# Expert items: the gated tile as 128 rows with one transpose, and index tables over full 128-row tiles

**Profile.** The page is one execution under the profiler, slowest core; times in us unless marked ns, Lnnn a source line. Parts: engine busy times, 40 slices in busy tenths (PEclk is TensorE's granted clock), DMA queues, the critical chain, the costliest instruction groups (busy, mean ns, idle before and its releaser), DMA issues. The chain is left out here.

```text
span 667.8 us, 11401 instructions
## 1 busy us (share of the span) xinstructions
PE 609.0 (91%) x4151; PEld 414.5 (62%) x4151; DVE 274.8 (41%) x827; ACT 144.8 (22%) x325; POOL 117.0 (18%) x175
## 2 busy tenths in 40 slices
PE   8999999997999998599999999887999699999870
PEld 7777787764555555476666766576776456555430
DVE  3121331164443422625775777540105463433224
ACT  4212110170111111312111454421017011111100
POOL 0000000001323232005222322230000123232210
PEclk9999999997999999799999999999999799999965
DMA  8988016088999990899324776789949889999435
GB/s 309 341 301 334 1 44 279 6 337 321 368 410 406 411 379 35 330 387 373 113 78 127 237 251 218 265 283 393 412 191 354 334 304 412 410 411 402 155 121 213
DMA packets 63093, 184.61 MB, mean 276 GB/s; under 512 B 12366, under 2 KB 13056, under 8 KB 59326
## 3 DMA queue, kind: packets, MB, share of 16 engines
q1 hardware_dynamic: 51294, 153.17, 60.6%
q0 software_dynamic: 10400, 26.00, 11.0%
q10 hardware_dynamic: 1344, 4.72, 1.8%
HBM read 178.45 MB, written 13.50 MB: 287 GB/s over the span
## 5 line engine op out<-in xcount | busy, mean ns | idle before, releaser
L1447 PE MATMUL PS<-hT,half_b 128*128 128x288 f32 x384 | 98.1, 411 | 0.4 <-DMA half_b<-in_b_w_o 0.4
L1447 PEld LDWEIGHTS PS<-hT,half_b 128*128 128x128 f32 x384 | 72.0, 191 | 22.2 <-issue 2.2
L634 POOL DMA_INDIRECT zT<-h_rows,where x33 | 34.1, 1033 | 229.1 <-DMA h_rows<-tokbuf 199.4
L1447 PE MATMUL PS<-hT,half_a 128*128 128x288 f32 x256 | 66.4, 412 | 0.0
L639 POOL DMA_INDIRECT y_rows<-zT,where x33 | 33.4, 1012 | 154.0 <-ACT zT L810 148.9
L1447 PEld LDWEIGHTS PS<-hT,half_a 128*128 128x128 f32 x256 | 47.3, 190 | 16.8 <-DVE zT L1293 2.8
L1144 DVE COPY zT<-PS 128x128 f32<-128x128 f32 x33 | 9.6, 292 | 108.2 <-PE PS L1587 102.6
L1576 PE MATMUL PS<-ew_in,zT 128*64 128x256 f32 x416 | 50.2, 396 | 4.3 <-DMA ew_in<-in_moe_w_up 2.9
L1576 PEld LDWEIGHTS PS<-ew_in,zT 128*64 128x64 f32 x416 | 32.8, 143 | 23.2 <-issue 12.8
L810 ACT COPY zT<-PS 128x512 f32<-128x512 f32 x33 | 19.3, 585 | 96.5 <-PE PS L1598 96.5
L1074 DVE TENSOR_SCALAR zT<-lanes,slots 128x128 bf16<-128x128 bf16 (+1 forms) x222 | 38.7, 246 | 1.8 <-DVE slots L1177 1.3
(11 more groups left out here) (332 smaller groups left out, 933.2 us busy)
## 6 DMA issues: line engine op xcount, KB each, us to landing
ew_in<-in_moe_w_gate SPq DMA_DIRECT2D x13, 1024.0 KB, 12.7
ew_in<-in_moe_w_up SPq DMA_DIRECT2D x13, 1024.0 KB, 15.5
ew_down<-in_moe_w_down SPq DMA_DIRECT2D x13, 1024.0 KB, 16.1
half_b<-in_moe_w_gate SPq DMA_DIRECT2D x6, 1024.0 KB
half_b<-in_moe_w_up SPq DMA_DIRECT2D x6, 1024.0 KB
half_b<-in_moe_w_down SPq DMA_DIRECT2D x6, 1024.0 KB, 10.7
half_a<-in_moe_w_gate SPq DMA_DIRECT2D x6, 1024.0 KB, 12.0
half_a<-in_moe_w_up SPq DMA_DIRECT2D x6, 1024.0 KB, 13.7
```

The costliest lines, as they stand in the source:

```text
L634: pool.indirect_dma_start(out=x_slots[:, u, :], out_offset=None, in_=h_dram.rearrange("t (h n) -> (t h) n", h=2), in_offset=bass.IndirectO ...
L1447: mm = pe.matmul(PS[:, bank, 0:T], w[:, k, col:col + P], src[:, k, :], start=(k == 0), stop=(k == KT - 1))
```

**Timings so far.**

| | before |
|---|---|
| median of 3 runs | 668.92 us (668.8 to 670.35) |
| profiled execution, its own time | 669.54 us |
| span of the profiled execution | 667.8 us |
| TensorE (PE) busy | 609.0 us, 91% |
| TensorE weight loads (PEld) busy | 414.5 us, 62% |
| VectorE (DVE) busy | 274.8 us, 41% |
| ScalarE (ACT) busy | 144.8 us, 22% |
| GpSimd (POOL) busy | 117.0 us, 18% |
| expert items run, both layers | 33 |

**Computes.**

```
gates = one_hot(expert) * e_w                 # two experts a token
a = x @ w_gate[e];  b = x @ w_up[e]           # 1024 -> 256 each
hid = silu(a) * b * gates
y = sum over e of hid @ w_down[e]             # 256 -> 1024
```

**Patch.** The gated tile `hid` was 64 rows of 256: one VectorE operation wrote it, and two TensorE transposes of 64 rows turned it. Now it is 128 rows of 128: two VectorE operations, one for each set of every second column, write rows 0 to 63 and rows 64 to 127, and one 128x128 transpose turns it into the same place. The one-hot tiles and the table products of the third token tile (32 tokens) now use all 128 rows; the unused rows hold a slot number that matches no lane, which comes from the value that `place` is filled with at the start.

```diff
--- before.py
+++ after.py
@@ -23,6 +23,7 @@
 GRP = 4
 SLOT = 64
 HALF = 512
+NO_SLOT = -1048576.0
 
 
 def const_columns(T, TSA, TS):
@@ -229,7 +230,7 @@
         x_slotsT = z_flat[:, 1024:2048].rearrange("p (u j h n) -> p u j h n", u=2, j=4, h=2)
         y_slots = z_flat[:, 2048:3072].rearrange("p (u n) -> p u n", u=2)
         silu = z_flat[0:SLOT, 3072:3072 + EF]
-        hid = z_flat[0:SLOT, 3328:3328 + EF]
+        hid = z_flat[:, 3328:3328 + EF // FB]
         hidT = z_flat[:, 3584:3584 + FB * SLOT].rearrange("p (f n) -> p f n", f=FB)
         hots = [z_flat[:, at:at + 3 * P].bitcast(BF16).rearrange("p (c k n) -> p c k n", c=NT, k=2) for at in (3712, 4096)]
         x_scaled = z_flat[:, 0:NT * D].rearrange("p (c n) -> p c n", c=NT)
@@ -610,8 +611,8 @@
         def _(pool):
             for tile, value in ((ones, 1.0), (mean_d, 1.0 / D), (mean_h, 1.0 / P), (eps, EPS), (zero, 0.0)):
                 pool.memset(tile[:, :], value).then_inc(S["fill"], 1)
-            for tile in (lg, place, past_slot):
-                pool.memset(tile[:, :, :], 0.0).then_inc(S["fill"], 1)
+            for tile, value in ((lg, 0.0), (place, NO_SLOT), (past_slot, 0.0)):
+                pool.memset(tile[:, :, :], value).then_inc(S["fill"], 1)
             pool.wait_ge(S["const_in"], 32)
             pool.tensor_copy(lanes[:, :], cst[:, cols["lanes"]]).then_inc(S["fill"], 1)
             pool.tensor_copy(before_half[:, :], before).then_inc(S["fill"], 1)
@@ -1069,9 +1070,9 @@
             def one_hot(l, q):
 
 
-                for c, (_, m) in enumerate(tok):
+                for c in range(NT):
                     for k in range(2):
-                        last = dve.tensor_scalar(hot_of(q)[0:m, c, k, :], lanes[0:m, :], slots[0:m, c, k:k + 1],
+                        last = dve.tensor_scalar(hot_of(q)[:, c, k, :], lanes[:, :], slots[:, c, k:k + 1],
                                                  -float(SLOT * q) if isinstance(q, int) else 0.0, ALU.subtract, ALU.is_equal)
                 last.then_inc(E[l]["hot"], 1)
 
@@ -1135,8 +1136,10 @@
                 def gated(q, r):
                     dve.wait_ge(el["silued"], q + 1)
                     upto(dve, el["ht"], q)
-                    dve.scalar_tensor_tensor(out=hid, in0=PS[SLOT:2 * SLOT, 2 + u_of(q), 0:EF], scalar=found[0:SLOT, r, 2:3],
-                                             in1=silu, op0=ALU.mult, op1=ALU.mult).then_inc(el["hid"], 1)
+                    for f in range(FB):
+                        last = dve.scalar_tensor_tensor(out=hid[f * SLOT:(f + 1) * SLOT, :], in0=PS[SLOT:2 * SLOT, 2 + u_of(q), bass.ds(f, P, FB)],
+                                                        scalar=found[0:SLOT, r, 2:3], in1=silu[:, bass.ds(f, P, FB)], op0=ALU.mult, op1=ALU.mult)
+                    last.then_inc(el["hid"], 1)
 
                 def gated_up(q):
                     dve.wait_ge(el["ht"], q + 1)
@@ -1523,9 +1526,9 @@
                     pe.wait_ge(el["hot"], turn_of(q) + 1)
                     upto(pe, el["idx"], 2 * turn_of(q))
                     w = 9 if whole else 6
-                    for c, (_, m) in enumerate(tok):
+                    for c in range(NT):
                         for k in range(2):
-                            mm = pe.matmul(PS[:, 7, 0:w], hot_of(q)[0:m, c, k, :], marks[0:m, c, k, 0:w],
+                            mm = pe.matmul(PS[:, 7, 0:w], hot_of(q)[:, c, k, :], marks[:, c, k, 0:w],
                                            start=(c == 0 and k == 0), stop=(c == CH and k == 1))
                     mm.then_inc(el["tab"], 1)
 
@@ -1534,9 +1537,9 @@
                     pe.wait_ge(S["marked"], l + 1)
                     pe.wait_ge(el["idx"], 4)
                     for q in range(2):
-                        for c, (_, m) in enumerate(tok):
+                        for c in range(NT):
                             for k in range(2):
-                                mm = pe.matmul(PS[:, 7, 3 * q:3 * q + 3], hots[q][0:m, c, k, :], marks[0:m, c, k, 6:9],
+                                mm = pe.matmul(PS[:, 7, 3 * q:3 * q + 3], hots[q][:, c, k, :], marks[:, c, k, 6:9],
                                                start=(c == 0 and k == 0), stop=(c == CH and k == 1))
                     mm.then_inc(el["tab"], 1)
 
@@ -1583,9 +1586,7 @@
                     upto(pe, el["ht_sb"], q)
                     if not isinstance(q, int):
                         pe.sem_inc(S["held"], 1)
-                    for f in range(FB):
-                        mm = pe.transpose(PS[:, 4, f * SLOT:(f + 1) * SLOT], hid[:, bass.ds(f, P, FB)], ident[0:SLOT, 0:SLOT])
-                    mm.then_inc(el["ht"], 1)
+                    pe.transpose(PS[:, 4, 0:FB * SLOT], hid, ident).then_inc(el["ht"], 1)
 
                 def down(q, w_down, s, landed_down, free):
```

**Estimate beforehand.** The prediction took TensorE to bound the unrolled expert steps. About 0.19 us saved an item in 30 unrolled items is 5.7 us, so 668.9 less 5.7 gives 663.2 us, range 660.8 to 666.6.

**After the run.** The kernel now needs 1.5% less time.

The changed kernel takes 657.92 us (median of 4 runs, 656.22 to 663.24) against 668.86 us before (4 runs, 668.58 to 670.35): 10.9 us less. The ratio is 0.985, with a 95% interval of 0.981 to 0.989. The profiled execution took 657.21 us, with a span of 655.5 us.

A forecast was written before the change was run, and what follows sets the result against it.

The forecast's parts named there:

- TensorE sets the pace: Unrolled expert steps: waits run from one TensorE group to the next, so TensorE time saved shortens the item.
- Layer 0's gain: Time saved in layer 0 should pass through attention, since everything behind it waits for the expert sum; no separate size.
- The full-row tables ... I count nothing for them: Table products on all 128 rows: columns and instructions stay the same in number, so no gain was counted.
- The slot should fall from 0.38 to about 0.17 to 0.20 us: Gated tile, unrolled items: one 128x128 transpose replaces two of 64 rows, saving about 0.19 us an item.
- About 1.1 us of slack: Unrolled items, x_tile's end to the next gate products: this gap takes the 0.28 us of added VectorE work.
- the feared overrun: Half-width VectorE operations add 1.46 us, overrunning the slack by some 0.4 us an item: 681 us; slower given 0.04.
- In the loop ... about cancel: Three loop items, nothing overlapping: some 0.28 us lost in `gated` against some 0.2 us gained in the transposes.

**Why the prediction was half right.**

I predicted 663.2 us, a gain of 5.7; the gain was 10.9. The main cause of the measured outcome is that TensorE paid for changes of array shape between its short groups, that is, whenever the next instruction used another number of rows or columns of its array. Before, an item went from 64 columns to 64 rows, 128 rows, 32 rows, 128 rows and back to 64 columns; after, from 64 columns to 128 and back. Three of five changes are gone in every item with a table, and the shorter groups bring an unrolled item from 6.70 to 6.30 us. That such changes cost time is shown by a kernel with the same instructions as before in an order with two changes more: its item took 6.87 us, and the kernel 672.1 us. Beside that run and the other trials named below, the kernel before took 667.48 us.

- **"TensorE sets the pace" held.** The gain is in the TensorE steps. From the first gated-tile transpose of the unrolled steps to the last, 90.07 us became 85.24 in layer 1 and 84.74 in layer 0. Layer 0's gain passed through attention, as forecast: layer 1's first gated-tile transpose started at 527.27 us and not at 533.09.
- **"The full-row tables ... I count nothing for them" is the step that failed.** I gave the full-row tables no gain because they have as many columns and instructions as before. That is so, but the 32-row products forced two changes of row count in every table. The tables alone took 0.18 us off an item, 4.7 us in 26 steps by that figure, and brought the kernel from 667.48 to 664.02 us, where I had nothing.
- **"The slot should fall from 0.38 to about 0.17 to 0.20 us" had the size nearly right, by luck, and the place wrong.** The slot is the time of the gated tile's transposes in the chain of waits. I had priced one 128x128 transpose at 0.17 us, a quarter of the four row transposes' 0.68; but those 0.68 us hold a change of shape ahead of them too, and a transpose among its like costs 0.11. The slot fell only to 0.26 us. But the table behind it fell by another 0.10, as it no longer follows a 64-row transpose. The gated tile alone took 0.23 us off an item (6.70 to 6.47), where I had 0.19, and brought the kernel from 667.48 to 661.93 us. Of that, 0.11 us is put down to the transpose (a second one added to the changed kernel costs that much) and the remaining 0.12 to the change of shape. This takes a 64-row transpose to cost as much as a 128-row one, which no run tried alone; the two of 64 rows start 0.17 us apart (586.65 and 586.82), the two of 128 rows 0.16 (573.19 and 573.35).
- **"About 1.1 us of slack" held.** The added VectorE work was to fit between the end of x_tile, the operation that prepares the next item's rows, and the next gate products. It grew by 0.24 us an item (0.28 estimated), 0.8 us are left, and in the unrolled steps behind the first gated tile TensorE never waited for it. So the feared overrun, with each half operation taking twice the old 0.48 us, did not come: the two took 0.72 us together. (Its sum should read 1.44 us, 2 x 0.96 - 0.48, and not 1.46.)
- **"In the loop ... about cancel" was near.** I had set the longer VectorE work there against the shorter transposes. From `gated` to the down product the last loop item of layer 1 became 0.12 us longer (1.48 to 1.60); three items make this small.

The two parts add up in the step: 0.18 + 0.23 = 0.41 us, with 0.40 measured together. In the kernels' times they do not quite: 5.6 us with the gated tile alone and 3.5 with the tables alone make 9.0 (rounded), and the whole change gained 10.9. In the profile of the gated tile alone, two steps of layer 1 that waited for a late gather of token rows cost 2.2 us. Thirteen steps a layer with a table give 26 x 0.40 = 10.4 us. One step a layer without a table gives 0.30 us, read as (0.38 + 0.68 + 1.87) - (0.26 + 0.48 + 1.89). The whole is 11.0 us, close to the 10.9 measured. Some of this closeness is luck, since the late gathers and the last loop item, below, are not in the sum: in the profiled executions the unrolled steps show 5.3 us in layer 0 and 4.8 in layer 1.

I took the price of a transpose from rows that stood in another neighbourhood. The Trainium skill, "TensorEngine Tiling (Array Packing)", section "Tiling Modes", says that changing the tiling mode, and not just the tile, drains TensorE. If another number of rows or columns is another mode, the traces agree and add the price: the reordered table paid 0.17 us for two changes. Applied before the result, this rule would have pointed to the tables.

The timelines show where the time goes. Before, the table's first weight load (PEld) starts together with its product (0.01 us ahead), after the 64-row transposes have started; after, it starts 0.16 us ahead, together with the 128-row transpose. Before and then after (start us, us, engine, line, operation):

```profile
587.02 0.30 PEld L1528 LDWEIGHTS PS<-marks,zT 128*128 128x128 bf16 x6
587.03 0.39 PE L1528 MATMUL PS<-marks,zT 128*128 128x9 bf16 x6
```

```profile
584.63 0.36 PEld L1531 LDWEIGHTS PS<-marks,zT 128*128 128x128 bf16 x6
584.79 0.30 PE L1531 MATMUL PS<-marks,zT 128*128 128x9 bf16 x6
```

So here, at a change of shape, the next weight load is not started early.

Not all of the step reached the end. The chain of waits of the changed kernel passes twice through the gather of token rows in layer 1, here once (start us, us, what; L1561 are the row transposes that need the rows):

```profile
565.89 0.58 PE PS L1561 x4
...
569.77 1.02 POOL y_rows L640
...
571.09 7.49 DMA zT<-h_rows,where
...
578.62 0.75 PE PS L1561 x4
```

The gather is issued behind a scatter on GpSimd and lands just too late for the shorter step. The thirteen steps and the last, short one would take 13 x 6.30 + 2.63 = 84.53 us; they took 85.24, so the late gathers, two in layer 1, cost 0.7 us. Before the change no unrolled step of layer 1 after the first waited for a gather.

The profiled executions differ by 12.3 us, more than the medians. The 1.4 us on top can be found in the last loop item, where TensorE has just waited 7 to 8 us for weights. The windows of its gate products and of its down product, before and then after (columns: stretch, its length, busy time of PE, PEld, DVE, ACT, POOL, granted clock, DMA share, GB/s):

```profile
637.80:644.40 6.60, 6.58 (x34) 3.61 (x35) 1.91 (x11) 0.00 (x0) 1.05 (x1) 0.55 0.25 99
646.60:649.90 3.30, 3.25 (x9) 0.87 (x10) 0.00 (x0) 0.00 (x0) 0.00 (x0) 0.59 0.00 0
```

```profile
628.00:633.00 5.00, 5.00 (x32) 2.90 (x32) 1.54 (x10) 0.00 (x0) 0.64 (x1) 0.72 0.19 76
635.40:637.40 2.00, 1.95 (x9) 0.66 (x9) 0.00 (x0) 0.00 (x0) 0.00 (x0) 1.00 0.00 0
```

The clock stood near its lower level (1.2 GHz) for nearly all of these two groups before, and came back to the full one (2.4 GHz) before the down product after the change. The two groups took 6.59 + 3.21 us before and 5.03 + 1.95 after, 2.8 us less, while the weights ahead of them took 0.9 us longer to arrive (7.38, then 8.24). The kernel with the reordered table, otherwise the kernel before, also had its last down product in 1.95 us at a granted clock of 1.00. So that product can be fast without the change; whether the change has a part in it was not tried. Why the runs of the changed kernel spread more (656.22 to 663.24 us) was not tried; late gathers are one candidate.

**What to carry to other kernels.**

Where TensorE sets the pace and its groups are short, write down the rows and columns of the array that each instruction uses, in order, and count the changes: here each cost about 0.1 us (0.08 for one in the reordered table, 0.12 worked out for the one behind the 64-row transposes), as much as a whole 128x128 transpose (0.11). Padding a short operand to full rows, with entries that match nothing, can be worth more than the work that it adds: it took 0.18 us off an item here. Price an instruction from a row with the same neighbours, or test it by reordering the same instructions.

**What the runs showed that I had not expected.**

- A change of shape is booked partly on the group behind it: the row transposes took 0.68 us behind a 32-row product and 0.58 behind a 128-row one.
- Six table products of 128 rows and nine columns take 0.13 us among 128-row neighbours, 0.022 us each; in the kernel before the same group took 0.32 us, because of the changes before and inside it.
- A step that is 0.4 us shorter used up the slack of the gather: some steps of the changed kernel wait for it.
